# A third u block joins the seven-product pairs of an encoder kernel

## What was changed

The third u block is no longer computed feature-major. It becomes the first block of the paired sequence, is made token-major in the DV columns, and is turned by four transposes (`mt`) at step 5, which ScalarE copies to where `mu2` was copied. The 16 blocks make eight pairs. VectorE forms the first pair's first two weight sums before the second u block is kept, and the activation sums before the copies of the up-projection. The convolution and the normalization of the dilated queries and keys come at later steps; the weight sums of the first output product come after the sums of its activations. X is reloaded in four quarters, each after the last product that reads that quarter.

```diff
-CONV_AT = {3: 2, 5: 0, 7: 1, 9: 3, 11: 4}
+CONV_AT = {7: 2, 9: 0, 11: 1, 13: 3, 14: 4}
-N_PAIR = N_SEQ // 2
+                 (7, "p6"): 27, (7, "p5"): 28}
+SEQ = ["mu2"] + [f"m{j}" for j in range(N_SEQ)]
+N_PAIR = len(SEQ) // 2
...
-                pool.wait_ge(*ready(f"c12_{N_PAIR - 1}", l))
-                pool.dma_start(X[:, :, :], x_dram if l else a["x_t"]).then_inc(x_back, 16)
+                for q, name in ((1, "p6"), (2, "w"), (0, "p5"), (3, "c12")):
+                    pool.wait_ge(*ready(f"{name}_{N_PAIR - 1}", l))
+                    pool.dma_start(X[:, 4 * q:4 * q + 4, :], (x_dram if l else a["x_t"])[:, 4 * q:4 * q + 4, :]).then_inc(x_back[q], 16)
...
                 pe.wait_ge(*after("xn_n", l))
-                project_u(2, l)
-
                 pe.wait_ge(*after("gate_b", l))
...
+                    if at == 5:
+
+                        for n in ("c11", "p5", "c21", "c12"):
+                            pe.wait_ge(*copied(f"{n}_0", l))
+                        pe.wait_ge(*freed("mt", l))
+                        for b in range(2):
+                            for t in range(NT):
+                                last = pe.transpose(bank("mt")[:, b * S + t * P:b * S + (t + 1) * P], PR[:, t, U_TOK + b * P:U_TOK + (b + 1) * P], ident)
+                        last.then_inc(*made("mt"))
...
-                for j in range(2 * N_PAIR, N_SEQ):
-                    for t in range(NT):
-                        main(j, t)
-                        step(NT * j + t - 1)
-
                 queries_keys(0, l)
...
+                dve.wait_ge(*ready("mu0", l))
+                weight_sum(0, 0)
+                weight_sum(1, 0)
+                keep_u(1)
+                for h in range(2):
+                    x = XN[:, h * HK:(h + 1) * HK, :]
+                    ins = dve.tensor_tensor(x, x, rstd_b[:, 0:S].unsqueeze(1).to_broadcast([P, HK, S]), ALU.mult)
...
+                own.did(dve.tensor_tensor(a_sum[:, 1], a_sum[:, 0], quarter[0][0], ALU.subtract))
+                own.did(dve.tensor_tensor(a_sum[:, 2], quarter[0][0], quarter[1][0], ALU.subtract))
+                own.wait()
+                dve.tensor_tensor(a_sum[:, 3], quarter[0][1], a_sum[:, 1], ALU.subtract).then_inc(*signal("a_sums"))
...
-                    if at in (7, 11):
-                        squares_of(at // 4 - 1)
-                    if at == 11:
+                    if at in (7, 15):
+                        squares_of(at // 8)
+                    if at == 15:
                         dve.wait_ge(*after("d_std", l))
...
+                ya_sums()
                 for n in (1, 2, 3):
                     a_sums(n, 0)
-                ya_sums()
                 dve.wait_ge(rw_in, (l + 1) * 16)
...
-                dve.wait_ge(x_back, 16 * (l + 1))
                 for u in range(N_APAIR):
+                    dve.wait_ge(x_back[u], 16 * (l + 1))
...
-                act.wait_ge(*ready("mu2", l))
-                for b in range(2):
-                    ins = act.activation(u_raw(4 + b), bank("mu2")[:, b * S:(b + 1) * S], ACT.Copy)
-                ins.then_inc(*read("mu2"))
```

More of the change, by code:

```diff
@@ L72 @@
 C_PR = MO + W_M
+U_TOK = DV
 CH = 256
@@ L108 @@
 STEP_AFTER = {"p6": 0, "w": 1, "p5": 2, "c12": 3}
-DILATED_AFTER = {(5, "p6"): 20, (5, "w"): 21, (5, "c21"): 22, (6, "p1"): 23, (6, "c11"): 24, (6, "p5"): 25, (6, "c12"): 26}
-N_PAIR = N_SEQ // 2
+DILATED_AFTER = {(5, "p6"): 20, (5, "w"): 21, (5, "c21"): 22, (6, "p1"): 23, (6, "c11"): 24, (6, "p5"): 25, (6, "c12"): 26,
+                 (7, "p6"): 27, (7, "p5"): 28}
+SEQ = ["mu2"] + [f"m{j}" for j in range(N_SEQ)]
+N_PAIR = len(SEQ) // 2
 HK = KT // 2
@@ L214, in plan_banks @@
             b.once(f"up{t}{j}", [4, 5, 6, 7, 2, 3, 4, 5][4 * t + j])
-    b.once("mu2", 2)
     for d in range(2):
@@ L225, in plan_banks @@
                 plan_step(b, at)
-    for j in range(2 * N_PAIR, N_SEQ):
-        b.once(f"m{j}", N_PAIR % 2)
-        for t in range(NT):
-            plan_step(b, NT * j + t - 1)
     plan_queries_keys(b, 0)
@@ L291, in plan_step @@
 def plan_step(b, at):
+    if at == 5:
+        b.once("mt", 3)
     if at in MLA_AT:
@@ L374 @@
 LAST_READER.update({f"B{u}": f"bc21_{u}" for u in range(N_BPAIR)})
-LAST_READER.update({f"m{j}": f"{('c21', 'c12')[j % 2]}_{j // 2}" for j in range(2 * N_PAIR)})
+LAST_READER.update({name: f"{('c21', 'c12')[j % 2]}_{j // 2}" for j, name in enumerate(SEQ)})
 LAST_READER.update({f"{n}{j}_{i}": f"{n}_{i}" for n in ("g0", "u0", "g1", "u1") for j in range(2) for i in range(NE // 2)})
@@ L537, in build @@
         halves_in = {f"{n}{j}": sem(f"halves_in_{n}{j}") for n in ("g0", "u0", "g1", "u1", "dn0", "dn1") for j in range(2)}
-        x_out, x_back = sem("x_out"), sem("x_back")
+        x_out, x_back = sem("x_out"), [sem(f"x_back{q}") for q in range(4)]
         x_first, c0_first = sem("x_first"), sem("c0_first")
@@ L620, in w_of @@
         def w_of(j):
-            return slot(f"m{j}").rearrange("p (k c) -> p k c", k=KT)
+            return slot(SEQ[j]).rearrange("p (k c) -> p k c", k=KT)
         y_sum = probf[:, 0:4 * HB * P].rearrange("p (n k s) -> p n k s", n=4, k=HB)
@@ L848, in _ @@
                     load_maxima(h)
-            pool.wait_ge(x_back, 16 * DEPTH)
+            for q in range(4):
+                pool.wait_ge(x_back[q], 16 * DEPTH)
             pool.wait_ge(bias_out, 32 + 16 * (DEPTH - 1))
@@ L1124, in _ @@
                     last.then_inc(*made(f"rows{d}"))
[L1126 to L1129, removed]
                 def product(name, u):
@@ L1140, in product @@
                         for j in range(2):
-                            pe.wait_ge(*loaded(f"m{2 * u + j}", l))
+                            pe.wait_ge(*loaded(SEQ[2 * u + j], l))
                     if name in ("p6", "w", "c21"):
@@ L1197, in _ @@
                                 pe.wait_ge(*after("v_ones", l))
-                                for u2 in range((N_SEQ - 6) // 2, (N_SEQ - 3) // 2):
+                                for u2 in range((N_SEQ - 5) // 2, (N_SEQ - 2) // 2 + 1):
                                     for n2 in ("c11", "p5", "c21", "c12"):
@@ L1492, in of @@
             def of(j):
+                j -= 1
+                if j < 0:
+                    return [(0, U_TOK, CH)]
                 if N_SEQ - 6 <= j < N_SEQ - 3:
@@ L1582, in convolve @@
                     dve.wait_ge(*loaded("mw", l))
+                    dve.wait_ge(*copied("mt", l))
                 own.wait()
@@ L1700, in _ @@
                                             rt[:, 4 + n, :, :].unsqueeze(2).to_broadcast([P, NT, H_A, HALF])))
[L1702 to L1729, removed]
                 def weight_sum(n, u):
@@ L1735, in weight_sum @@
                         for j in (2 * u, 2 * u + 1):
-                            dve.wait_ge(*loaded(f"m{j}", l))
+                            dve.wait_ge(*loaded(SEQ[j], l))
                         if u:
@@ L1748, in weight_sum @@
                         dve.tensor_tensor(wa[:, HK:KT, :], wa[:, HK:KT, :], w_sum[:, 1], ALU.subtract).then_inc(*signal("w_sums"))
+                dve.wait_ge(*ready("mu0", l))
[5 more added lines that the diff above has]
+                    ins = dve.tensor_tensor(x, x, rstd_b[:, 0:S].unsqueeze(1).to_broadcast([P, HK, S]), ALU.mult)
+                    if h == 0:
+                        own.did(ins)
+                    else:
+                        ins.then_inc(*signal("xn_n"))
+                own.wait()
+                dve.wait_ge(*after("xn_n", l))
+                if l:
+                    dve.wait_ge(x_out, 16 * l)
+                quarter = [[XN[:, k * HK:(k + 1) * HK, t * P:(t + 1) * P] for k in range(2)] for t in range(2)]
+                do(dve.tensor_tensor(a_sum[:, 0], quarter[1][0], quarter[1][1], ALU.add))
+                own.did(dve.tensor_tensor(a_sum[:, 1], a_sum[:, 0], quarter[0][0], ALU.subtract))
+                own.did(dve.tensor_tensor(a_sum[:, 2], quarter[0][0], quarter[1][0], ALU.subtract))
+                own.wait()
+                dve.tensor_tensor(a_sum[:, 3], quarter[0][1], a_sum[:, 1], ALU.subtract).then_inc(*signal("a_sums"))
+                for t in range(NT):
+                    for j in (2, 3):
+                        name = f"up{t}{j}"
+                        h = 4 * (j - 2)
+                        src = bank(name).rearrange("p (h w) -> p h w", h=4)
+                        dve.wait_ge(*ready(name, l))
+                        dve.tensor_copy(kv[:, t, h:h + 4, 0:NOPE], src[:, :, 0:NOPE])
+                        dve.tensor_copy(v_mla[:, t, h * DV_A:(h + 4) * DV_A].rearrange("p (h w) -> p h w", h=4),
+                                        src[:, :, NOPE:]).then_inc(*read(name))
                 dve.wait_ge(*copied("up01", l))
@@ L1759, in _ @@
                 dve.tensor_tensor(x2, rtmp[:, 2, :, :, :], rtmp[:, 3, :, :, :], ALU.add).then_inc(*signal("a_roped"))
-                dve.wait_ge(*ready("mu0", l))
-                weight_sum(0, 0)
                 dve.wait_ge(*after("a_sq", l))
```

(29 more changed lines are left out.)

## What the kernel has to compute

```python
for l in range(DEPTH):
    xn = rms_norm(x, norm_mix[l])
    c_q, c_kv, k_rope, dq, dk, dv, mu, mv, mo, mg = jnp.split(xn @ w_in[l], split_at, axis=-1)
    y_mla = mla_mixer(c_q, c_kv, k_rope, cos, sin, ...)
    y_dil = dilated_mixer(dq, dk, dv, rel_bias, ...)
    y_ml = mlstm_mixer(mu, mv, mo, mg, ...)      # u: a 5-tap convolution over tokens, silu, then q and k
    x = x + jnp.concatenate([y_mla, y_dil, y_ml], axis=-1) @ w_out[l]
    x = x + hier_moe(rms_norm(x, norm_ffn[l]), ...)
```

## Baseline

| | |
|---|---|
| Median of 3 runs | 1827.36 us (1826.84 to 1828.09) |
| Profiled execution, its own time | 1829.1 us |
| Its span | 1827.3 us |
| TensorE busy (PE) | 1815.0 us, 99% |
| VectorE busy (DVE) | 737.0 us, 40% |
| ScalarE busy (ACT) | 313.7 us, 17% |
| PE's share of the chain that ended last | 96% |
| Share of 16 DMA engines, hardware queue | 71.0% |

### Profiler output for the unedited kernel

The page is one execution under the profiler, slowest core; times in us unless marked ns, Lnnn a source line. Parts: engine busy times, 40 slices in busy tenths (PEclk is TensorE's granted clock), DMA queues, the critical chain, the costliest instruction groups (busy, mean ns, idle before and its releaser), DMA issues.

```text
span 1827.3 us, 28277 instructions
## 1 busy us (share of the span) xinstructions
PE 1815.0 (99%) x12238; PEld 1376.1 (75%) x12238; DVE 737.0 (40%) x1531; ACT 313.7 (17%) x846; POOL 13.8 (1%) x27
## 2 busy tenths in 40 slices
PE   9999999999999999999999999999999999999999
PEld 8788888899765667656597888878996666666665
DVE  3477665676202121121235675656761021221123
ACT  3022222211201111011021231232121111110010
POOL 1000000000000000000000000000000000000000
PEclk9999999999999999999999999999999999999999
DMA  9443443437999999999884343443579999999997
GB/s 375 150 164 116 172 167 133 173 140 292 376 425 424 427 428 426 427 427 422 358 341 156 126 184 112 160 189 118 213 290 364 426 420 428 426 428 427 428 421 293
DMA packets 51150, 546.90 MB, mean 299 GB/s; under 512 B 5840, under 2 KB 6224, under 8 KB 13776
## 3 DMA queue, kind: packets, MB, share of 16 engines
q1 hardware_dynamic: 48528, 531.47, 71.0%
q0 software_dynamic: 2496, 13.57, 2.0%
HBM read 540.78 MB, written 4.24 MB: 298 GB/s over the span
## 4 chain that ended last, share of the span: by engine, by line
PE 96%; DMA 2%; SPq 1%; DVE 0%; issue 0%; ACT 0%; DVEq 0%
PE ps L855 93%; DMA ring<-in_moe_w_down 1%; PE ps L909 1%; SPq L753 1%; PE ps L1328 0%; DMA ring<-in_w_lat 0%; PE ps L925 0%; PE ps L917 0%; PE ps L1215 0%; PE ps L1387 0%; PE ps L1008 0%; DVE ring L1924 0%; PE ps L1096 0%; PE ps L1123 0%; PE ps L1162 0%
## 5 line engine op out<-in xcount | busy, mean ns | idle before, releaser
L855 PE MATMUL ps<-ring,scr 128*64 128x256 f32 (+2 forms) x3488 | 624.7, 423 | 0.9 <-issue 0.5
L855 PEld LDWEIGHTS ps<-ring,scr 128*64 128x64 f32 (+1 forms) x3488 | 337.5, 138 | 213.1 <-issue 120.6
L855 PE MATMUL ps<-ring,XN 128*128 128x256 f32 (+2 forms) x1184 | 244.4, 363 | 2.8 <-DMA ring<-in_w_lat 2.7
L855 PEld LDWEIGHTS ps<-ring,XN 128*128 128x128 f32 x1184 | 212.3, 191 | 23.8 <-DMA ring<-in_w_lat 3.3
L855 PE MATMUL ps<-ring,X 128*128 128x256 f32 x896 | 200.6, 379 | 0.0
L855 PE MATMUL ps<-XN,ring 128*128 128x128 f32 (+1 forms) x1312 | 195.8, 306 | 0.0
L855 PEld LDWEIGHTS ps<-XN,ring 128*128 128x128 f32 x1312 | 180.2, 191 | 12.7 <-issue 3.1
L855 PEld LDWEIGHTS ps<-ring,X 128*128 128x128 f32 x896 | 169.6, 190 | 22.7
L855 PE MATMUL ps<-PR,scr 128*64 128x256 f32 (+2 forms) x704 | 173.8, 402 | 0.0
L2199 DVE TENSOR_TENSOR v_mla<-scr,ps 128x256 f32<-128x256 f32 x32 | 13.5, 421 | 390.6 <-PE ps L855 390.6
L855 PE MATMUL ps<-BIAS,scr 128*64 128x256 f32 (+1 forms) x576 | 149.4, 416 | 0.0
(11 more groups left out here) (278 smaller groups left out, 1456.7 us busy)
## 6 DMA issues: line engine op xcount, KB each, us to landing
ring<-in_moe_w_gate SPq DMA_DIRECT2D x38, 2048.0 KB, 21.1
ring<-in_w_main SPq DMA_DIRECT2D x36, 2048.0 KB, 9.5
ring<-in_moe_w_down SPq DMA_DIRECT2D x32, 2048.0 KB, 22.7
ring<-in_moe_w_up SPq DMA_DIRECT2D x30, 2048.0 KB, 17.8
ring<-in_w_out_a SPq DMA_DIRECT2D x16, 1280.0 KB, 5.8
PR<-in_moe_w_up SPq DMA_DIRECT2D x10, 2048.0 KB, 16.7
XN<-in_moe_w_down SPq DMA_DIRECT2D x10, 2048.0 KB, 20.2
ring<-in_moe_w_up SPq DMA_DIRECT2D x20, 1024.0 KB, 21.7
```

Source lines behind the costliest of these rows:

```text
L855: return pe.matmul(o, lhsT, rhs, start=start, stop=stop, skip_group_check=True)
```

## A guess before measuring

TensorE was taken to bound the kernel, busy 99% of the span. Per layer -3.0 + 7.8 + 3 + 0.5 gave about +8.3 us, +16.6 us for two layers: 1844 us, range 1833 to 1851.

## On the chip

Run time went up by 2.1%.

The median after the change is 1865.86 us (1864.92 to 1867.89) against 1827.72 us before: a ratio of 1.0209, 95% interval 1.0197 to 1.0221, or 38 us more. The forecast had the direction but not the size: 1844 us, in a range that ends at 1851 us.

What follows compares the result with a forecast made beforehand.

Steps and rivals of the forecast that it cites:

- The pairing saves about 3.0 us of TensorE per layer: Per layer, 56 matmuls replace 64 and four transposes give back 0.44 us; TensorE's work falls by about 3.0 us.
- The first c11 product will wait about 7.8 us per layer for ScalarE's copy of p1, behind the root, gate rows and table loads: First pair: TensorE is free near 90.1, c11 starts near 97.9 after ScalarE's copy; about 7.8 us new wait per layer.
- At the output projection the three weight sums push VectorE's first add by about 3 us: End of stage: three 1.48 us sums follow the last pair, delaying the add c11 needs; about 3 us more waiting.
- The later normalization of dilated queries and keys may cost 0.5 us: Query and key normalization, later and with less attention work to cover it, may cost another 0.5 us per layer.
- A new wait counts at its length: TensorE, busy 99% of the span, has no gap where the change acts; every new wait counts in full.

## Review

### Why the prediction had the direction and not the size

The main cause of the 38 us is that the removed blocks of TensorE's work had been covering two chains on other engines and queues: the work that leads up to ScalarE's copy of p1, and the load of the router's weights that VectorE waits for. TensorE now stands 15.0 us for the first pair and 17.1 us where the output projection begins, and the matmuls right after each wait run at half clock, about 9 to 11 us more. Against this stand some 5 us of saved matmuls. With both waits taken away and the change otherwise kept, the kernel took 1824.43 us, 0.9984 of before (0.9975 to 0.9994), so these account for the loss.

- *The pairing saves about 3.0 us of TensorE per layer.* About right by TensorE's busy time, 2.5 us per layer once the waits are gone; the medians show 3.1 us for both layers together.
- *The first c11 product will wait about 7.8 us per layer for ScalarE's copy of p1, behind the root, gate rows and table loads.* Right in mechanism and size: 7.49 us in each layer, ended by that copy. With the copy ahead of the gate rows, 1.2 us of 15.0 were left and the kernel took 1843.15 us. Dating each operation of the other engines again, from the operation that feeds it, gave this number from the trace of before.
- *At the output projection the three weight sums push VectorE's first add by about 3 us.* This step failed. The term itself is there: with the router's weights loaded early, 2.5 us per layer of waiting stayed, though no run takes the weight sums alone out of it. But the chain that was added up held only VectorE's own operations. It also passes a wait for the router's weights, which before ended after 1.4 us at no cost, and which the forecast put at nothing. The load now stands behind four loads of 1280 KB that bunch at the end of the stage, lands 13.5 us after its issue instead of 5.1, and makes the wait 8.2 and 8.8 us. Moving this one load forward took the wait from 17.1 to 5.0 us and the kernel to 1853.04 us; putting the weight sums back in their old order, with the load where it was, left it at 1867.24 us in one run. The Trainium skill's DMA: Bandwidth & Descriptors, section Queues, rings and completion order, says that each DMA engine consumes the descriptors of a ring in ring order. The trace agrees: the same 256 KB landed 4.0 us after their issue once they went ahead of the large loads.
- *The later normalization of dilated queries and keys may cost 0.5 us.* No such wait is in the list of TensorE's waits after the change.
- *A new wait counts at its length.* The forecast added nothing for the clock, and this failed too. After the first wait the granted clock was 0.50 for 3.2 us and the product took 6.53 us in place of 3.62. With the waits filled by matmuls that nobody reads, the clock stayed at 1.00 in three of the four places (two waits in each of two layers) and the kernel took 1857.02 us, 8.8 us less, with nothing else changed. The Trainium skill's TensorE: Matmul & The Clock Gate, Part 1, says that a clock gate passes half or all of the array's pulses depending on how busy it has been, and that for modeling the ramp penalty is under 1% of a typical kernel's span. The trace agrees: 9 to 11 of 1864.1 us are 0.5 to 0.6%; here that is about twice what the change saves.

By terms for two layers: -5 for the matmuls, +15 and +17 for the waits, +9 to +11 for the clock, 36 to 38 us together. Forecast were -6, +15.6, +6 and +1. About 11 us are missing in the second wait and about 10 in the clock.

### What to carry to other kernels

Before work is taken from the engine that bounds a kernel, list what ran under it, on every other engine and in the DMA queues, and move each chain forward step by step to the wait that it ends; a wait for a load that is harmless today belongs in that chain with its landing time worked out anew. Look at what a small load stands behind in its queue when large loads ahead of it are held up and then go out together. And price a wait of TensorE like the ones here, 7 to 9 us, at 2 to 3 us more than its length, for the half-speed matmuls after it.

### What the runs showed of the hardware that was not expected

A wait as short as 2.50 us, in the run with only the router's load moved, was already followed by a stretch of 3.7 us at a mean granted clock of 0.62 (its first product took 3.90 us instead of 2.40), and one of 2.20 us, in the run with the filled waits, by 2.4 us at 0.65 (4.12 us instead of 2.40). Waits of 0.80 and 1.27 us in that run left the clock at 1.00. The length of one wait alone does not tell: the kernel before shows 0.56 from 1367 to 1370 us, with no longer wait ahead of it than 0.86 us, after TensorE had been busy for 2.14 of the 3 us from 1361 to 1364. The same 256 KB load took 4.0, 5.1 or 13.5 us from issue to landing, by what had been issued ahead of it.
